# The four sums of the sample search's compare move from VectorE to ScalarE

**Trace summary.** The page is one execution under the profiler, slowest core; times in us unless marked ns, Lnnn a source line. Parts: engine busy times, 40 slices in busy tenths (PEclk is TensorE's granted clock), DMA queues, the critical chain, the costliest instruction groups (busy, mean ns, idle before and its releaser), DMA issues.

```text
span 2698.8 us, 42468 instructions
## 1 busy us (share of the span) xinstructions
PE 2592.4 (96%) x16989; PEld 2357.3 (87%) x16989; DVE 1510.3 (56%) x2990; ACT 670.5 (25%) x1552; POOL 536.1 (20%) x518
## 2 busy tenths in 40 slices
PE   8999999999999999999999699999999999999997
PEld 8999999999998747897777577768999999999997
DVE  5563565446542168898687766326564465546543
ACT  1110122012201246662222255402220122012212
POOL 5230233023301011110000012313330233023300
PEclk9999999999999999998998799999999999999999
DMA  7474346524652113320000022004564246534642
GB/s 188 125 180 118 85 128 173 131 67 129 173 136 64 48 36 101 93 89 17 1 17 2 10 57 58 21 2 117 132 169 127 66 127 174 136 81 125 168 118 91
DMA packets 456372, 261.68 MB, mean 97 GB/s; under 512 B 21720, under 2 KB 448840, under 8 KB 456176
## 3 DMA queue, kind: packets, MB, share of 16 engines
q1 hardware_dynamic: 448736, 238.48, 33.5%
q0 software_dynamic: 7440, 20.49, 2.7%
HBM read 252.12 MB, written 6.81 MB: 96 GB/s over the span
## 4 chain that ended last, share of the span: by engine, by line
PE 83%; DVE 11%; issue 3%; ACT 2%; SPq 1%; DMA 0%; DVEq 0%; ACTq 0%
PE ps L1701 33%; PE ps L1767 20%; PE ps L536 8%; PE ps L541 6%; PE ps L868 4%; PE ps L603 2%; PE ps L759 2%; PE ps L662 1%; PE ps L733 1%; PE ps L581 1%; PE ps L594 1%; PE ps L746 1%; DVE aux L1310 1%; DVE weight_ring L1395 1%; SPq L1563 1%
## 5 line engine op out<-in xcount | busy, mean ns | idle before, releaser
L1701 PE MATMUL ps<-aux,big 128*128 128x172 f32 x2112 | 333.7, 311 | 14.6 <-ACT big L1902 14.5
L2082 DVE TENSOR_TENSOR weight_ring<-ps,big 128x172 f32<-128x172 f32 x396 | 123.6, 330 | 388.7 <-ACT big L1902 351.6
L1701 PEld LDWEIGHTS ps<-aux,big 128*128 128x128 f32 x2112 | 316.0, 191 | 19.7 <-ACT big L1902 17.7
L1701 PE MATMUL ps<-weight_ring 128*128 128x172 f32 x2112 | 329.6, 309 | 0.0
L1701 PE MATMUL ps<-acts,weight_ring 128*128 128x172 f32 x2112 | 319.2, 309 | 2.6 <-DMA weight_ring<-ffn_wu 1.0
L1701 PEld LDWEIGHTS ps<-acts,weight_ring 128*128 128x128 f32 x2112 | 310.8, 190 | 3.8 <-issue 2.6
L1701 PEld LDWEIGHTS ps<-weight_ring 128*128 128x128 f32 x2112 | 313.8, 190 | 0.0
L536 PE MATMUL ps<-acts,weight_ring 128*128 128x344 f32 x768 | 240.8, 465 | 0.0
L1767 PE MATMUL ps<-big 128*128 128x172 f32 x1584 | 238.8, 309 | 0.0
L1767 PEld LDWEIGHTS ps<-big 128*128 128x128 f32 x1584 | 233.1, 190 | 0.0
L536 PEld LDWEIGHTS ps<-acts,weight_ring 128*128 128x128 f32 x768 | 145.1, 195 | 80.7 <-issue 16.4
(11 more groups left out here) (346 smaller groups left out, 3665.1 us busy)
## 6 DMA issues: line engine op xcount, KB each, us to landing
weight_ring<-ffn_wg SPq DMA_DIRECT2D x132, 512.0 KB, 5.2
weight_ring<-ffn_wu SPq DMA_DIRECT2D x132, 512.0 KB, 7.1
down_weights<-ffn_wd SPq DMA_DIRECT2D x24, 1408.0 KB, 11.5
weight_ring<-ffn_wd SPq DMA_DIRECT2D x24, 1408.0 KB, 9.7
weight_ring<-w_in SPq DMA_DIRECT2D x9, 1024.0 KB, 5.1
weight_ring<-w_in SPq DMA_DIRECT2D x8, 512.0 KB, 4.6
weight_ring<-w_out SPq DMA_DIRECT2D x4, 1024.0 KB, 6.2
big<-x_prompt SPq DMA_DIRECT2D x7, 512.0 KB, 6.2
```

What stands on the lines that cost most here:

```text
L1701: last = M(PS[:, 3 * m + bank, 0:QW], lhs[:, i, :], rhs[:, i, :], start=begin and i == 0, stop=end and i == KH - 1, skip_group_check=True)
L2082: V.tensor_tensor((CG, CU)[m][:, (out, i)[m], :], PS[:, 3 * m + bank, 0:QW], ST[:, m, part, :], ALU.add)\
```

**Timings so far.**

| what | value |
|---|---|
| time, median of 3 runs | 2705.53 us (2698.17 to 2706.47) |
| the profiled execution's own time | 2700.48 us |
| its span | 2698.8 us |
| TensorE matmul busy, whole span | 2592.4 us (96%) |
| VectorE / ScalarE busy, whole span | 1510.3 us (56%) / 670.5 us (25%) |
| 1225 to 1285 us: TensorE / VectorE / ScalarE busy | 53.73 / 48.23 / 12.88 us of 60 |
| 1285 to 1345 us: the same | 57.89 / 39.06 / 15.87 us of 60 |
| 32 compares of line 1173 (VectorE), 1239.3 to 1451.5 us | 22.3 us, 696 ns each |
| 32 reduces of line 1175 (VectorE) | 21.9 us, 683 ns each |
| TensorE's granted clock, 1225 to 1285 / 1285 to 1345 us | 0.89 / 0.97 |

**Task.**

```python
score = indexer_scores(qi, wi, ki_all, valid[None])   # 8 samples x 8193 keys
_, idx = lax.top_k(score, n_sel)                      # n_sel = 256
```

**Change tried.** VectorE writes only the compare and signals `passed`; it no longer has the reduce. ScalarE reads the compare in four Copies in place, one for each group, each with a running sum into one column of DCNT, and then signals TensorE. ScalarE's list takes these sums in the same places in which TensorE has its counts.

```diff
+            def sample_count(t, lv, e):
+                if (t, lv, e) in DEC_SLOTS:
+                    act.wait_ge(passed, 3 * NBITS + DEC_SLOTS.index((t, lv, e)) + 1)
+                    for g in range(4):
+                        last = A(DCMP[:, g, :], DCMP[:, g, :], ACT.Copy, accum_out=DCNT[:, g:g + 1])
+                    last.then_inc(dcmp_done, 1)
             for t in range(4):
                 for lv in range(NPASS):
+                    sample_count(t, lv, 0)
                     if lv >= 5:
                         block_copy(t, lv)
-                    for u in BESIDE[t][lv]:
+                    here = BESIDE[t][lv]
+                    if len(here) > 1:
+                        unit(here[0])
+                    sample_count(t, lv, 1)
+                    for u in here[1:] if len(here) > 1 else here:
                         unit(u)
...
-                link(V.tensor_tensor(DCMP, SDEC, cand[:, 6:10].unsqueeze(2).to_broadcast([P, 4, PAGE + 1]), ALU.is_ge))
+                V.tensor_tensor(DCMP, SDEC, cand[:, 6:10].unsqueeze(2).to_broadcast([P, 4, PAGE + 1]), ALU.is_ge).then_inc(passed, 1)
+                dve.wait_ge(passed, 3 * NBITS + k + 1)
                 V.tensor_scalar(CAND[:, 6:10], CAND[:, 6:10], BITS[:, k + 1:k + 2], None, ALU.bitwise_xor)
-                V.tensor_reduce(DCNT, DCMP, AX.X, ALU.add).then_inc(dcmp_done, 1)
```

**After the run.** The edit cost 1.6% of the run time.

The changed kernel takes 2745.32 us (median; 2740.88 to 2754.21), the kernel before 2701.85 us in the same session. The ratio is 1.0159, with a 95% interval of 1.0135 to 1.0183: slower by about 43 us. The profiled execution has a span of 2743.1 us, 44.3 us more than the 2698.8 us of before.

The account below looks back on a forecast made before the run. TensorE, running its list in order, was taken to set the pace from 1239 to 1453 us. Waits of 46, 17 and 4 us, less 7, gave 60 us; 15 us of slow stretches came on top: likeliest 2780 us, range 2745 to 2815.

Parts of the forecast that it names:

- the prediction's main argument: On in-order ScalarE the four sums stand behind the unit's evacuation, so TensorE waits about 2.4 us at such a count.
- The counts that follow a unit on TensorE: In the search, 19 of 32 counts each wait 0.2 + 0.4 + 1.8 = 2.4 us for their sums: 46 us.
- The six counts behind a block copy: Second counts of levels 5 and 6, behind block copy and sums, come about 2.8 us later: 17 us.
- The seven other second counts of a level: The other seven second counts in the search were said to gain some 0.5 us each: 4 us.
- The waits for VectorE that vanish: TensorE's waits for VectorE in the search that vanish give back 7 us.
- The clock: In the search, more and longer TensorE gaps bring more stretches like the 4.89 us unit taking 7.04 us: 15 us.
- The strongest way to the other side: Sums as early as the reduce remove the 7.6 us and some mask waits in the search; ends near 2694 us.
- the forecast's rule: On TensorE in the search, more and longer gaps should bring more slow stretches, say 15 us.

**Why the prediction was right in its cause and too high in its size.**

The prediction was 2780 us, slower by 74 us, with a range of 2745 to 2815. Measured were 2745.32 us, slower by 43 us (ratio 1.0159, interval 1.0135 to 1.0183), at the very lower end of the range; that it lies inside by 0.3 us is luck. The direction and the cause were right; the largest term of the sum was sized at nearly twice its worth.

The main cause is the place of the sums in ScalarE's list. They stand behind the evacuation of the projection unit that TensorE works on (ScalarE's move of the unit's result to its place, line 916), and at levels 5 and 6 behind the block copy, so that TensorE's next count (the small matmul that adds the sums up, line 617) has to wait for both; TensorE's waits at the counts rose from 7.6 to 39.9 us. That was the prediction's main argument, and the chip bears it out: with the same 128 sums put ahead of those evacuations and block copies, and nothing else changed, the kernel took 2705.71 us, a ratio of 1.0001 (0.9983 to 1.0018) to the kernel before. With as many sums on ScalarE in the places of the change but the counts fed by VectorE's reduce again, it took 2704.66 us (1.0005); so the extra work on ScalarE, by itself, costs nothing that the time shows.

The prediction added up what TensorE would wait at the counts, by what stands ahead of their sums, took off the waits for VectorE, and put a term for the clock on top:

- **The counts that follow a unit on TensorE: 19 of 2.4 us, 46 us, were forecast; 14 waited, mostly 1.6 to 1.7 us, 24.1 us in all. This is the step that failed.** Some 12 of the 22 us are the number. In the five counts at the head of levels 6 and 7 the unit ahead is one whose evacuation ScalarE does only after the last level, so the sums were not held up, and these counts do not wait at all. The list of the changed code says so, and it was not followed far enough. The rest is mostly the length of a sum. The prediction added 0.25 us for a Copy and 0.19 us for the read of its accumulator, four times, 1.8 us; in the trace the four sums start 0.29 to 0.30 us apart and take 1.3 us in all. The trace of before already showed this, in ScalarE's own pass counts (its lines stand below this list). Durations of a row were added where starts should have been subtracted. The Trainium skill, "ScalarE: Activation LUTs", in the section "What ACT_TABLE_LOAD costs", gives 186 ns + 0.833 ns a column for an ACTIVATE with immediate scale and bias, and an overlap of about 93 ns back to back. An estimate from that page's figures, 293 ns for 129 columns, is close to the 300 ns of the trace; the overlap of about 0.1 us, here between a Copy and the read of an accumulator, is close to the page's too.
- **The six counts behind a block copy: forecast 17 us, measured 14.5 us** (2.16 to 2.75 us each). With these six alone left behind the block copies the kernel took 2714.84 us, 9.1 us more than with all sums early.
- **The seven other second counts of a level: forecast 4 us, measured 1.3 us** in two of them.
- **The waits for VectorE that vanish: forecast 7 us back, measured 11.0 us**: the 7.6 us for the reduce, and 3.4 us of the 5.8 us of its other waits for VectorE. So the waits, forecast at 60 us net, came to 39.9 - 11.0 = 28.9 us. VectorE's relief is worth more when nothing takes it away: with the sums left out altogether the kernel took 2687.12 us, 15 us less than before. In the changed kernel VectorE only waits longer for the counts, 70.7 us for 23.5.
- **The clock: forecast some 15 us, from more and longer waits; measured 10.9 us in the search**, where the same 1351 matmuls run at a granted clock of 0.90 in place of 0.93. In one place a unit of 4.89 us took 5.99 us, behind a wait of 1.64 us: from 1253.10 to 1256.50 us the granted clock was 0.50, its lower level, while TensorE worked without a gap, and behind that it was 1.00 again. The Trainium skill, "TensorE: Matmul & The Clock Gate", in the section "What's actually happening", says that the throttle is released by activity; that one place agrees. In the traces this part went with the waits behind evacuations, not with the waits as a whole: with these 14 sets of sums early and the other six still behind the block copies, TensorE stood still for 28.5 us in the search, twice the 14.3 us of before, and yet the granted clock was 0.98 and the matmuls were busy for 180.3 us (189.4 before, 200.3 with the change). So the forecast's rule, the more waiting the more slow stretches, does not hold, and that its size came near is in part luck. Which waits bring the clock down stays open.

These are the pass counts, Copies with a running sum over up to 1,024 columns, in the trace of before (start us, us, engine, line, operation). Each line begins about 0.1 us before the one ahead has ended.

```profile
1019.48 1.06 ACT L950 ACTIVATE big<-big 128x1024 f32<-128x1024 f32 x1 [0.26 <-DVE big L1156]
1020.44 0.19 ACT L950 ACTIVATION_READ_ACCUMULATOR big<-big 128x1 f32 x1
1020.53 0.93 ACT L950 ACTIVATE big<-big 128x896 f32<-128x896 f32 x1
```

The busy time of the whole span grew by 16.1 us (2608.5 for 2592.4), but what lies outside the search is not shown to come from the change: 6.0 us of it lie behind the search, and the kernel with the early sums, whose time is that of before, loses more there.

The strongest way to the other side that the prediction named, sums that come as early as the reduce does and a time near 2694 us, was not reached by the early sums either: they cost 2705.71 us. They still leave 11.9 us of waits at the counts, most of them at second counts, where the compare is only just done.

What stays open: in the kernel with early sums the search, first to last count, took 196.93 us and so 6.7 us less than before, and yet the time is the same. The gain is lost behind the search, where nothing was changed. These are the rows of the windows from the last count to the end, of the kernel before and of the one with early sums (stretch, length, busy us and instructions of TensorE's matmuls, its weight loads, VectorE, ScalarE and GpSimd, then the granted clock, the DMA's share and GB/s).

```profile
1453.11:2698.80 1245.69, 1185.00 (x7884) 1091.05 (x7884) 655.36 (x1254) 295.04 (x713) 270.18 (x231) 0.97 0.37 96
1446.58:2702.60 1256.02, 1195.94 (x7884) 1100.64 (x7884) 654.23 (x1253) 296.08 (x715) 270.15 (x231) 0.96 0.36 96
```

The same 7884 matmuls are busy for 10.9 us longer, and that is the whole difference of 10.3 us. The granted clock is lower soon behind the search: 0.79 for 0.82 over the next 107 us, and 0.89 for 0.96 over the 140 us after that. Why was not tried.

**What to carry to other kernels.**

When a step moves to another engine, look up what stands ahead of it in that engine's own list, and ask what that work waits for: here 1.3 us of sums for each bit, on an engine that is 26% busy, cost 43 us, because 20 of the 32 sets stood behind an evacuation or a copy that could only start when the waiting engine had finished the work ahead of it. Put such a step in the list at the point where its input is ready, not at the point where its result is used. And take the pace of a chain of short instructions from the differences of their starts, not from the sum of their durations.

**What the runs showed of the hardware.**

A Copy with a running sum and the read of its accumulator overlap on ScalarE, with each other and with the next pair: Copy and read of 129 columns (0.30 and 0.19 us) repeat every 0.29 to 0.30 us. And the evacuations of line 916 have 17 table loads of 1.28 us from 1235 us to the end of the search, with the 128 Copies between them as without: the Copies caused none.

Waits of TensorE alone do not tell its clock: with 28.5 us of standing still in 208.73 us of search the granted clock was 0.98, with 14.3 us in 203.65 us it was 0.93, and with 42.5 us in 242.84 us it was 0.90.
